# Choices in seven parts, the first gathered choice before the second block's one-hots, and four adaLN chunks behind the input projection

## The diff under test

A choice of blocks 2 and 3, after the first, is cut into seven parts, one behind each of pairs 3 to 9 of the 16 before it is needed, and is settled behind pair 11. The first choice of block 2 moves from behind the second dense block's one-hots to in front of them, and GpSimd issues its first four gathers before its share of those one-hots. Four of the twelve adaLN chunks of the second layer are loaded, multiplied, copied and stored at the end of the input projection's stage; eight remain in `conv_and_decays`.

```diff
+LATER_FIRST = 4
...
+    def load_later(sp, chunk_done):
+
+        for q in range(LATER_FIRST):
+            c, cols = in_chunks + q, slice(q * COLS, (q + 1) * COLS)
+            sp.wait_ge(chunk_done, c + 1)
+            sp.dma_start(stream.ring[:, c % RING, :, :], next_w[:, :, cols]).then_inc(stream.loaded[c % RING], 16)
+        for q in range(LATER_FIRST):
+            cols = slice(q * COLS, (q + 1) * COLS)
+            if q:
+                sp.wait_ge(row_kept, 16 * q)
+            sp.dma_start(row_bias, next_b[:, cols]).then_inc(row_loaded, 16)
+            sp.wait_ge(row_added, q + 1)
+            sp.dma_start(later[:, cols], row_out).then_inc(row_kept, 16)
+        sp.wait_ge(row_kept, 16 * LATER_FIRST)
+
+    def multiply_later(pe, chunk_done, half_free):
+
+        for q in range(LATER_FIRST):
+            c = in_chunks + q
+            pe.wait_ge(stream.loaded[c % RING], 16 * (c // RING + 1))
+            pe.wait_ge(half_free, c + 1)
+            for k in range(KD):
+                last = pe.matmul(core.psum[:, TB * (c % RING), :], core.cond[:, k, :], stream.ring[:, c % RING, k, :],
+                                 start=(k == 0), stop=(k == KD - 1))
+            last.then_inc(chunk_done, 1)
+
+    def read_later(act, chunk_done, half_free):
+
+        for q in range(LATER_FIRST):
+            c = in_chunks + q
+            act.wait_ge(chunk_done, c + RING + 1)
+            if q:
+                act.wait_ge(row_kept, 16 * q)
+            act.copy(row_out, core.psum[0:1, TB * (c % RING), :])
+            act.drain().then_inc(row_copied, 1)
+            act.sem_inc(half_free, 1)
...
+                pool.wait_ge(row_loaded, 16 * (q + 1))
+                pool.wait_ge(row_copied, q + 1)
+                pool.tensor_tensor(row_out, row_out, row_bias, ALU.add).then_inc(row_added, 1)
...
+    done = LATER_FIRST * COLS
+    ada_w = core.A["ada_w"][1][:, done:].rearrange("(k p) n -> p k n", p=P)
+    ada_b = core.A["ada_b"][1][done:].unsqueeze(0)
+    later_rest = later[:, done:]
+    chunks = 6 * D // COLS - LATER_FIRST
...
-            later_rows(0, 2)
+            later_rows(0, 1)
...
+FIRST_PART, CHOICE_PARTS = 3, 7
...
+    def best_sides(k, first, last):
+
         b, quarter = k // QUARTERS, k % QUARTERS
-        own = slice(k * slots, (k + 1) * slots)
-
         scored = scores[:, b, quarter * COLS:(quarter + 1) * COLS]
-        top16(dve, rows_of(scored, rows), rows_of(work, rows), rows_of(best, rows), rows_of(where, rows))
+        views = [rows_of(ap, rows)[first:last] for ap in (scored, work, best, where)]
+        top16(dve, *views)
...
+    def choose_part(k, part):
+
+        if part < 2:
+            best_sides(k, part * rows // 2, (part + 1) * rows // 2)
+        if part == 2:
+            candidates()
+            best_pairs(0, heads // 2)
+        if part == 3:
+            best_pairs(heads // 2, heads)
+            below_best(k)
+        if part == 4 or part == 5:
+            decode(k, part - 4)
+        if part == 6:
+            name_experts(k)
...
+            def gather(slot):
+
+                at = first_slot + slot
+                pool.indirect_dma_start(core.page(page_of[slot]), None, uv_tab,
+                                        bass.IndirectOffsetOnAxis(ap=experts[:, at:at + 1], axis=0))\
+                    .then_inc(uv_loaded[page_of[slot]], 16)
...
+                if n * HOT_BATCH == P:
+                    pool.wait_ge(chosen, turn[first_choice] + 1)
+                    for slot in range(EARLY * PAIR):
+                        gather(slot)
...
-            for slot in range(slots):
+            for slot in range(EARLY * PAIR, slots):
...
-                if p % CHOICE_PAIRS == CHOICE_PAIRS // 2 and k < len(GATHERED) * QUARTERS:
-                    choose(first_choice + k)
-                    settle(first_choice + k)
+                k, step = p // CHOICE_PAIRS + 1, p % CHOICE_PAIRS
+                if k < len(GATHERED) * QUARTERS:
+                    if FIRST_PART <= step < FIRST_PART + CHOICE_PARTS:
+                        choose_part(first_choice + k, step - FIRST_PART)
+                    if step == FIRST_PART + CHOICE_PARTS + 1:
+                        settle(first_choice + k)
...
             for c in range(QUARTERS):
                 settle(DENSE[1] * QUARTERS + c)
-            dve.wait_ge(turned_read, 2)
-            weighted_hots(P // HOT_BATCH, 2 * P // HOT_BATCH)
             dve.wait_ge(scores_ready, 2 * QUARTERS)
             choose(first_choice)
+            dve.wait_ge(turned_read, 2)
+            weighted_hots(P // HOT_BATCH, P // HOT_BATCH + 2)
             settle(first_choice)
+            weighted_hots(P // HOT_BATCH + 2, 2 * P // HOT_BATCH)
             for p in range(EARLY):
                 pair(p)
                 due(p)
...
-                k = p // CHOICE_PAIRS + 1
-                if p % CHOICE_PAIRS == CHOICE_PAIRS // 2 and k < len(GATHERED) * QUARTERS:
+                k, step = p // CHOICE_PAIRS + 1, p % CHOICE_PAIRS
+                if k < len(GATHERED) * QUARTERS and step == FIRST_PART + CHOICE_PARTS:
                     exps(first_choice + k)
 
...
                 for kind, i in filler(g):
                     hidden(i)
-            exps(first_choice)
+                if g == BLOCK_BUILDS + 1:
+                    exps(first_choice)
             for p in range(EARLY):
                 weigh(p)
                 due(p)
```

More of the change, by code:

```diff
@@ L202, in weight_stream @@
 def weight_stream(core, stream, product, evacuate, engine="vector", first_wait=None, after_pair=None, beside=None,
-                  last_load=None):
+                  last_load=None, last_products=None, last_reads=None):
     name = stream.name
@@ L230, in _ @@
             if last_load is not None:
-                last_load(sp)
+                last_load(sp, chunk_done)
         @block.tensor
@@ L245, in _ @@
                 multiply(c, c // RING, c % RING, width)
+            if last_products is not None:
+                last_products(pe, chunk_done, half_free)
         def reader(e):
@@ L265, in reader @@
                 read(c, c % RING, width)
+            if last_reads is not None:
+                last_reads(e, chunk_done, half_free)
         if beside is not None:
@@ L335, in evacuate, with load_x @@
         dve.tensor_tensor(mod[:, cols], core.psum[:, TB * s, :], mod[:, cols], ALU.add)
-    def load_x(sp):
+    def load_x(sp, chunk_done):
         sp.dma_start(core.x[:, :, :], core.A["x"][0].rearrange("(b p) d -> p b d", p=P)).then_inc(x_loaded, 16)
@@ L464, in even_parameters, with even_in @@
     return Columns(core, "even", cols, rows, [parts, [(0, taps)]]), par, tap
-def even_in(core, stream, par, tap, piece_room):
+LATER_FIRST = 4
+def even_in(core, stream, par, tap, piece_room, row_room, later):
     z = core.page(4, 6).rearrange("p (a b) -> p a b", b=S)
@@ L482, in even_in @@
     own_piece = piece_room[:, :].rearrange("p (k n) -> p k n", k=KD)
+    row_out, row_bias = row_room[0:1, 0, :], row_room[0:1, 1, :]
+    row_loaded, row_copied, row_added, row_kept = (
+        core.sem("later_first_" + n) for n in ("bias_loaded", "copied", "added", "kept"))
+    next_w = core.A["ada_w"][1].rearrange("(k p) n -> p k n", p=P)
+    next_b = core.A["ada_b"][1].unsqueeze(0)
+    in_chunks = (stream.w.shape[2] + COLS - 1) // COLS
+    def load_later(sp, chunk_done):
[29 more added lines that the diff above has]
+            act.sem_inc(half_free, 1)
     def evacuate(act, c, s, width):
@@ L553, in even_in @@
     weight_stream(core, stream, channel_products(core, core.hT), evacuate, engine="scalar",
-                  after_pair=gates, beside=beside)
+                  after_pair=gates, beside=beside, last_load=load_later, last_products=multiply_later,
+                  last_reads=read_later)
 def mix_token(dve, par, tmp, z, tile, first_mu, m=P):
@@ L616, in conv_and_decays @@
     ring = core.page(0, 4).rearrange("p (s k n) -> p s k n", s=RING, k=KD)
-    ada_w = core.A["ada_w"][1].rearrange("(k p) n -> p k n", p=P)
-    ada_b = core.A["ada_b"][1].unsqueeze(0)
-    chunks = 6 * D // COLS
+    done = LATER_FIRST * COLS
[3 more added lines that the diff above has]
+    chunks = 6 * D // COLS - LATER_FIRST
     w_loaded = [core.sem(f"later_w_loaded{s}") for s in range(RING)]
@@ L636, in store @@
             def store(c, s):
-                sp.dma_start(later[:, bass.ds(c * COLS, COLS)], out_row[0:1, s, :]).then_inc(row_stored[s], 16)
+                sp.dma_start(later_rest[:, bass.ds(c * COLS, COLS)], out_row[0:1, s, :]).then_inc(row_stored[s], 16)
             for s in range(RING):
@@ L707, in _ @@
             act.drain().then_inc(low_act, 1)
-            copy_rows(1, 2)
             act.wait_ge(w_sum, 1)
@@ L712, in _ @@
             act.drain().then_inc(w_read, 1)
-            copy_rows(2, 3)
+            copy_rows(1, 2)
             act.wait_ge(a_sum, 1)
@@ L717, in _ @@
             act.drain().then_inc(a_read, 1)
-            copy_rows(3, 4)
+            copy_rows(2, 3)
```

(74 more changed lines are left out.)

## The program it belongs to

```python
mod = cond @ ada_w[l] + ada_b[l]
...
s1, i1 = lax.top_k(s[:, :, 0], PEER_TOPK)
s2, i2 = lax.top_k(s[:, :, 1], PEER_TOPK)
cand = (s1[..., :, None] + s2[..., None, :]).reshape(
    PEER_TOKEN_BLOCK, PEER_HEADS, PEER_TOPK * PEER_TOPK)
top_s, top_i = lax.top_k(cand, PEER_TOPK)
e = (jnp.take_along_axis(i1, top_i // PEER_TOPK, axis=-1) * PEER_KEYS
     + jnp.take_along_axis(i2, top_i % PEER_TOPK, axis=-1))
gate = jax.nn.softmax(top_s.astype(jnp.float32), axis=-1).astype(hb.dtype)
act = jax.nn.gelu(jnp.einsum('thkd,td->thk', u_tab[e], hb), approximate=False) * gate
return jnp.einsum('thk,thkd->td', act, v_tab[e])
```

## Baseline

| | |
|---|---|
| time before | 3802.54 us, 3797.02 to 3807.08 |
| profiled execution, its own time | 3794.54 us |
| its span | 3792.7 us |
| PE busy | 3098.6 us, 82% |
| DVE busy | 2631.8 us, 69% |
| POOL busy | 1225.0 us, 32% |
| ACT busy | 689.3 us, 18% |
| mean DMA rate | 264 GB/s |

### One profiled run, no edit

One profiled execution on the slowest core, in us unless ns is written; L12 is line 12 of the kernel. 1 busy time (PEld: TensorE's weight loads), 2 busy tenths in 40 slices (PEclk: granted clock), 3 DMA queues, 4 the chain that ended last, 5 costly groups with the idle time before them and its releaser, 6 DMA issues. The chain is left out here.

```text
span 3792.7 us, 42327 instructions
## 1 busy us (share of the span) xinstructions
PE 3098.6 (82%) x14243; PEld 2039.9 (54%) x14243; DVE 2631.8 (69%) x4877; ACT 689.3 (18%) x1717; POOL 1225.0 (32%) x951
## 2 busy tenths in 40 slices
PE   7959887887699988998748977788498977977974
PEld 3424774876466555565313454677465654655641
DVE  4786762896677768677775164587677777777687
ACT  1102001144111111111111142124211111111111
POOL 2521000193333334333332010057333433433443
PEclk8979898998899999999869999898799999989987
DMA  6526013023999999999978301303599999999997
GB/s 232 175 70 222 5 46 113 1 100 127 398 402 385 409 381 385 409 379 388 387 297 332 136 2 45 113 23 150 231 401 410 383 383 383 411 380 384 410 380 292
DMA packets 273378, 1000.96 MB, mean 264 GB/s; under 512 B 19886, under 2 KB 87144, under 8 KB 205344
## 3 DMA queue, kind: packets, MB, share of 16 engines
q0 software_dynamic: 78112, 553.68, 36.0%
q1 hardware_dynamic: 132672, 413.41, 28.4%
q10 hardware_dynamic: 62400, 31.46, 2.8%
HBM read 962.80 MB, written 35.68 MB: 263 GB/s over the span
## 5 line engine op out<-in xcount | busy, mean ns | idle before, releaser
L2053 POOL DMA_INDIRECT pages<-in_uv,pages x512 | 816.0, 1594 | 1365.1 <-DVEq L2083 1233.0
L2391 PE MATMUL banks<-h_chan,u_ring 128*128 128x256 f32 x4096 | 961.9, 389 | 210.8 <-ACT h_tok L2262 109.2
L2391 PEld LDWEIGHTS banks<-h_chan,u_ring 128*128 128x128 f32 x4096 | 790.9, 195 | 444.2 <-issue 246.3
L2092 DVE CUSTOM_DVE_ANT_0 pages<-pages,h_tok 128x1024 f32<-128x1024 f32 x512 | 615.5, 1220 | 283.6 <-DMA pages<-in_uv,pages 281.5
L2081 DVE SCALAR_TENSOR_TENSOR gain_row<-pages,gain_row 128x1024 f32<-128x1024 f32 x508 | 652.4, 1284 | 61.0 <-issue 0.5
L2419 PE MATMUL banks<-mod_rows,h_chan 128*128 128x512 f32 x1024 | 473.4, 607 | 43.1 <-DVE h_chan L1923 43.1
L2419 PE MATMUL banks<-mod_rows,h_tok 128*128 128x512 f32 x1024 | 470.1, 603 | 46.1 <-DVE h_tok L1923 46.1
L2039 POOL TENSOR_SCALAR mod_rows<-c_rows,mod_rows 128x128 f32<-128x128 f32 x320 | 281.3, 897 | 286.4 <-ACTq L2229 212.4
L2419 PEld LDWEIGHTS banks<-mod_rows,h_chan 128*128 128x128 f32 x1024 | 198.0, 194 | 252.5 <-issue 246.7
L2419 PEld LDWEIGHTS banks<-mod_rows,h_tok 128*128 128x128 f32 x1024 | 197.2, 193 | 250.6 <-issue 244.7
L2244 ACT ACTIVATE pages<-pages 128x2 f32<-128x2 f32 x256 | 52.0, 203 | 1378.1 <-DVEq L2094 1377.6
(11 more groups left out here) (302 smaller groups left out, 2805.1 us busy)
## 6 DMA issues: line engine op xcount, KB each, us to landing
u_ring<-in_uT SPq DMA_DIRECT2D x256, 512.0 KB, 14.6
mod_rows<-in_uv SPq DMA_DIRECT2D x256, 512.0 KB, 14.8
pages<-in_ada_w SPq DMA_DIRECT2D x16, 2048.0 KB, 7.9
gate_grid<-pages SPq DMA_DIRECT2D x16, 2048.0 KB, 6.3
pages<-in_diff_w_qkv SPq DMA_DIRECT2D x12, 2048.0 KB, 15.9
pages<-in_peer_w_q SPq DMA_DIRECT2D x8, 2048.0 KB, 14.0
mod_rows<-gate_grid ACTq DMA_DIRECT2D x30, 512.0 KB, 33.8
cond<-gate_grid ACTq DMA_DIRECT2D x30, 512.0 KB, 34.4
```

Of the source, the lines that this page charges most:

```text
L2053: pool.indirect_dma_start(core.page(page_of[slot]), None, uv_tab, bass.IndirectOffsetOnAxis(ap=experts[:, at:at + 1], axis=0))\
L2092: dve.tensor_tensor_reduce(out=row_u, in0=row_u, in1=core.h[:, GATHERED[slot // SLOTS], :], scale=1.0, scalar=0.0, op0=ALU.mult, op1=ALU.a ...
L2391: last = pe.matmul(core.psum[:, 4 + i % G_RING, 0:DT], u_tiles[:, i % U_RING, d, :], core.hT[:, d, DENSE_TOKENS], start=(d == 0), stop=(d ...
```

## Forecast, written ahead of the run

The DMA engines were taken to bound the expert loops at 410 GB/s, with choices lowering the rate. Terms: 3802.5 - 60 (choices) + 10 (first choice) - 12 (adaLN chunks) = 3740 us, 8 times in 10 between 3705 and 3780.

## Timing with the edit

The kernel now needs 1.8% less time.

The changed kernel takes 3733.76 us (median, 3731.41 to 3738.99) where the kernel before took 3804.81 us in the runs beside it. The two medians lie 71 us apart. The ratio taken over all runs is 0.9819, with a 95% interval of 0.98 to 0.9837: 69 us faster, 62 to 76. The profiled execution has a span of 3737.1 us, against 3792.7.

The account below looks back on a forecast made before the run.

Parts of the forecast that it names:

- the lag within the gathers in flight: Expert loops: a seventh of a choice is under 3 us, a pair with a part about 8.3 us, DMA engines stay fed.
- 60 of 74 us: Expert loops: choices cost 19 of 410 GB/s, about 37 us per layer, 74 us in all; 60 expected back.
- The 3.3 MB: Expert loops: two gathers, a u tile and a v tile are 3.3 MB, 8.0 us at 410 GB/s.
- predicted 10 us of loss: First choice before the second block's one-hots: each layer loses about 5 us, 10 us in all.
- 12 + 4 us predicted: Second block's one-hots: first choice delays them about 12 us, GpSimd's four gathers delay its batch some 4 more.
- four gathers are moved out of the saturated loop, 4.2 MB, 10 us: Expert loop: four early gathers, 4.2 MB, leave the saturated loop, worth 10 us at 410 GB/s.
- predicted 12 us of gain: First mixer: four adaLN chunks less under the convolution stage gain 12 us after a cost of 3.
- 15 us of a shorter stage: First mixer: four chunks less bring VectorE's root, and the end, some 15 us forward; two chunks cost 14.0 us.
- 3 us of cost: Convolution: the moved chunks end near its end or a little behind it, costing 3 us.
- VectorE's root forward by 15 us: First mixer: the root VectorE awaits 22.9 us behind row products comes some 15 us earlier, and the end with it.
- The strongest way to the other side: Expert loops: gathers stay late, choices return nothing, both layers' one-hots start 16 us late, mixer gains nothing: 3834 us; slower 0.05.

## Afterwards

### Why the prediction came out right, and where a term of it was wrong

**The main cause: the choices in one piece ran the DMA engines dry, and in parts they don't.** Both expert loops are bound by the DMA engines, which move 410 GB/s when fed. The Trainium skill (DMA: Bandwidth & Descriptors, section "Where 436 GB/s comes from") puts the ceiling of SBUF's ports at 435 GB/s, and the measured rate lies 6% under it; that the ports are what binds here is shown by no run. The same section has a limit of about 358 GB/s per core bind the transfers between HBM and SBUF; this core alone moved 410, nearly all of it read from HBM, and the measurement decides. A choice held VectorE for 17 us. In that time no page was freed and no gather issued (GpSimd waited 20.5 us), no tile was loaded either (23.6 us between two u tiles), and in the 5 us from 2945 to 2950 of the trace before only 62 GB/s were moved. Cutting the 14 later choices in seven parts, and nothing else, made the kernel 56 us faster (46 to 65). The prediction said that the parts would keep the lag within the gathers in flight and bring 60 of 74 us. That is right as far as it goes, and so, nearly, is the size; it left out that the tile loads stop in a hold too.

Two further runs show that the length of one hold counts, and not VectorE's load. With the choices cut in two parts only, of 9.7 and 8.9 us, the gain was 58 us, as much as with seven of under 3 us. A search of 5.4 us more in each of the 14 unsplit choices cost 74 us (66 to 82), all of its 75.6. So a hold of 9 us is carried for nothing, and each microsecond added to 17 us is paid in full. If each hold loses only what lies over a fixed allowance, the 4.0 us that each choice gave back (56 / 14) put it at about 13 us; that is worked out, not measured.

What the runs do not separate is which engine's wait matters. In the kernel before, ScalarE too waited for the choice (17.6 us in the hold shown), since its exponentials stood at the same place of the loop. TensorE's u products then waited for ScalarE's tiles 11 times, 132.7 us in all. Both kernels with parts take the exponentials after the choice has ended, and in their traces that wait does not occur. So a part of the 56 us, and of the 9 us that are carried for nothing, can be due to ScalarE's exponentials being taken later. A kernel with the choice in one piece and only the exponentials moved would tell; it was not run.

The 74 us, of which I expected 60 back, were the fall of the rate (19 of 410 GB/s) over 800 us of loop in each layer, about 37 us a layer; measured from the first to the last value product of the dense experts the loops got shorter by 31.2 and 27.4 us with the parts alone. (The 3.3 MB that the prediction gave to one step of a loop are right only with 0.13 MB of gates; the four loads that it names are 3.15 MB.) One dip of the trace before, which lacks 6.2 us of DMA work, also says more than the 4.0 us a choice gave back. Where the remainder goes was not isolated. In the page after, the rate falls to 397 and 383 GB/s at the end of the first layer's loop and to 402 to 404 at the end of the second's, so these ends are not held by the DMA engines as fully as the middle; that this is the remainder is only argued.

**The first choice in front of the one-hots: predicted 10 us of loss, measured none.** Alone it gave a ratio of 0.9998 (0.9986 to 1.0009), and the whole change without it ran as fast as with it (0.9818 against 0.9819). The delay of the one-hots was right: 12 + 4 us predicted, 15.9 measured for the last of them. The step that failed is "four gathers are moved out of the saturated loop, 4.2 MB, 10 us". Six are: GpSimd waits for the stored stages only before its fifth and its seventh gather, and the first of these two waits is over by the time it has done its last one-hots, so the fifth and sixth gather too went out some 16 us before the seventh, ahead of the saturated stretch. Six are 6.3 MB, 15.3 us at 410 GB/s, which is the delay again. The bytes moved from 860 to 1050 differ by 0.6 MB, 1.4 us. So the one part of the change that does nothing is a delay and a prefetch that cancel.

**The adaLN chunks (four of the second layer's twelve, moved behind the input projection): predicted 12 us of gain, measured 10 (4 to 16) alone.** The prediction's two terms were 15 us of a shorter stage and 3 us of cost at the convolution beside which the moved chunks run. The stage got shorter by 14.3 us. The cost was sized too low: in the three kernels with the moved chunks the convolution ended at 267.3 to 269.5 us, in the five without them at 261.6 to 264.0, on the mean 5.6 us later. A later start of the convolution has a share in that (147.7 against 144.3 us on the mean, with ranges that overlap); whether the chunks cause it stays open. Together this brings the next block 8.7 us forward on the mean. One step of the working failed: the chunks that are gone were to bring VectorE's root forward by 15 us and the end with it. The root came only 7.2 us earlier, counted from the stage's first product. With two chunks less in front of it TensorE waited 3.8 us for ScalarE's activations, and at a granted clock of 0.60 from 306 to 312 its next eight products took 6.0 us where they had taken 3.7. The other 7.1 us came behind the root, where two chunks had kept TensorE busy for 14.0 us.

In sum the prediction had -60 + 10 - 12 = -62 us, and the three pieces alone measured -56, 0 and -10; the whole change measured -69 (-76 to -62), which agrees with their sum within the intervals. That the total came so near has a share of luck: 10 us of predicted loss did not come, and 4 and 2 us of predicted gain did not come either. The strongest way to the other side, that nothing would come back from the choices because VectorE's parts keep the gathers late, did not occur: the rate over the 400 us from 2900 to 3300 went from 391 to 410 GB/s.

### What to carry to other kernels

Where an engine that frees the buffers of a DMA stream has another job now and then, compare the length of that job in one piece with the work that is queued when it starts, and not its share of the engine's time. In this kernel 9 us in one piece were free and every microsecond added to 17 us was lost; two parts were as good as seven. Look also at which other engines wait in their own program order for that job's result, since they stop the loads that they use up. And before a delay is booked as a loss, count all the transfers that the new order lets go first, down to the wait that stops the next one.

### What the hardware showed that was not expected

During a hold TensorE fell to the lower clock (granted 0.50 from 2935 to 2950 in the kernel before) after it had run out of work at 2932.3, while the DMA engines were still full until about 2945. With no such holds the granted clock was 1.00 over 400 us. TensorE is not far from being the bound of these loops itself. Between two u loads of the kernel before, 8.0 us apart (2912.8 and 2920.9), its products take 3.7 + 3.6 us. After a hold it catches up (5.00 us busy in each window of 5 us from 2950 to 3020), and it was busy for 49.2 us of 50 from 2850 to 2900; in the same window of the changed kernel it was busy for 43.9, with the DMA engines at 410 GB/s in both.
